# A 512-column matmul form for three projections, and neighbourhood attention over 160 of 256 keys

### What is the reference?

```python
def neighbourhood_attention(q, k, v, rpb):        # 16 heads of 64
    ...
    c0 = jnp.clip(cols - kw // 2, 0, GRID_W - kw)  # GRID_W 64, kw 16; 4 rows
    col_idx = c0[:, None] + jnp.arange(kw)[None, :]
    ...
        s = jnp.einsum('bchd,brckhd->bhcrk', q_row, k_win).astype(jnp.float32) * scale
        ...
        s = s + bias.transpose(0, 2, 1, 3)[None].astype(jnp.float32)
        p = jax.nn.softmax(s.reshape(B, H, GRID_W, kh * kw), axis=-1)
        ...
        return jnp.einsum('bhcrk,brckhd->bchd', p, v_win)

def squared_relu_mlp(h, w1, w2):                  # 1024 -> 4096 -> 1024, twice
    a = jax.nn.relu(h @ w1)
    return (a * a) @ w2

def swiglu(x, w_in, w_out):                       # 1024 -> 2 * 2816 -> 1024, four times
    gate, up = jnp.split(x @ w_in, 2, axis=-1)
    return (jax.nn.silu(gate) * up) @ w_out

q = (x @ w_q)                                     # dilated attention: 1024 -> 3072
```

### What was edited?

The input parts now lie side by side (`in_both`), and the projections ff1 (4 of 16 chunks), fi (4 of 44 chunks) and dq (24 chunks), each with 8 contraction steps a chunk, use the form of 512 and 256 columns. The two halves of a bank are then added: ScalarE copies the upper half to SBUF, VectorE adds the lower one. In fi the gate is Silu on ScalarE rather than Tanh and a VectorE operation. In the neighbourhood attention the 128 queries of a block are 32 columns by 4 rows, so that a block needs 40 columns by 4 rows of keys, 160 of 256; the rest of the probabilities is zeroed once. The key norms move into the stage of the value projection, SP issues the bias loads between weight loads, the masked bias lies in six buffers, and scores use four banks. The transposes and the value matmuls stay as they are. The core of the diff:

```diff
+NA_COLS = 32 + NA_KW // 2
+NA_KEYS = GRID_H * NA_COLS
+NA_FROM = (0, GRID_W - NA_COLS)
...
-        in_hi = sb("in_hi", [P, DC, S], F32R)
-        in_lo = sb("in_lo", [P, DC, S], F32R)
+        in_both = sb("in_both", [P, DC, 2, S], F32R)
+        in_hi, in_lo = in_both[:, :, 0, :], in_both[:, :, 1, :]
...
+                        if name == "na_q" and k + j == 0:
+                            at = CCOL["namask"]
+                            for r in range(GRID_H):
+                                sp.dma_start(na_mask[32 * r:32 * r + 32].rearrange("p (t c) -> p t c", t=2),
+                                             dram["consts"][0:GRID_W, at:at + GRID_W].rearrange("(t p) c -> p t c", t=2)
+                                             ).then_inc(mask_landed, 16)
+                        if name == "na_k" and k + j < 5:
+                            heads = [k + j]
+                        elif name == "out_o" and k + j == 7:
+                            heads = range(5, NA_HEADS)
+                        else:
+                            heads = []
+                        for h in heads:
+                            if h >= 2:
+                                sp.wait_ge(bias_masked, h - 1)
+                            for r in range(GRID_H):
+                                at = (GRID_H - 1 - r) * GRID_W
+                                sp.dma_start(na_stage[h % 2][32 * r:32 * r + 32].rearrange("p (t k) -> p t k", t=2),
+                                             dram["rpb"][h, :, at:at + S].rearrange("(t p) k -> p t k", t=2)
+                                             ).then_inc(bias_landed[h % 2], 16)
...
+                    if whole:
+                        return halves(b, hi, lo, in_both[:, k], start, stop)
                     if src is acts and m < m_n - 1:
                         return halves(b, hi, lo, act_both[:, first_k + k], start, stop)
...
+                        if name in BIAS0 and s >= BIAS_BANKS[name]:
+                            pe.wait_ge(biased, BIAS0[name] + s - BIAS_BANKS[name] + 1)
...
+            def na_spread(i):
+                if i >= 2:
+                    pe.wait_ge(vec_normed, PAIR0["na"] + i - 1)
+                spread_pair("na", i, 4 + i % 2)
+            def in_values(i):
+                for c in ((13, 14), (15,), ())[min(i, 2)]:
+                    vec_sum_of("na", c)
+                if i == 4:
+                    pe.wait_ge(vec_rstd, ONCE["na"])
+                    pe.wait_ge(heads_wide_ready, 1)
+                    na_spread(0)
+                    na_spread(1)
+                if i == 6:
+                    na_spread(2)
+                    na_spread(3)
+            project_tokens("na_v", within=in_values)
...
+                if h == 0:
+                    pe.wait_ge(vec_normed, PAIR0["na"] + 4)
+                if h == 2:
+                    pe.wait_ge(acc_free, ACC0["na_v"] + 4)
+                for t in range(2):
+                    keys = half(h, 8).rearrange("p (r c) -> p r c", r=GRID_H)[:, :, NA_FROM[t]:NA_FROM[t] + NA_COLS]
+                    mm = nc.tensor.matmul(pt[:, NA_BANK[h % 4], t * S:t * S + NA_KEYS], half(h, 0)[:, t * P:t * P + P], keys,
+                                          start=True, stop=True)
+                return mm
...
-                    m0 = ACC0[f"ff1_{l}{h}"]
+                    name = f"ff1_{l}{h}"
+                    r0 = HALF0[name]
+                    def relu_half(m):
+                        if not isinstance(m.i, int) or m.base + r0 >= 2:
+                            act.wait_ge(relu_ready, m.shift(r0)(-1))
+                        nc.scalar.activation(act_c[m.base % 2], pt[:, m.base % 4, S:2 * S], ACT.Copy
+                                             ).then_inc(half_copied, 1)
...
-            def na_bias_load(h):
-                if h >= 2:
-                    act.wait_ge(biased, h - 1)
-                for t in range(2):
-                    for r2 in range(2):
-                        r = 2 * t + r2
-                        at = (GRID_H - 1 - r) * GRID_W
-                        act.dma_start(na_bias[h % 2][64 * r2:64 * r2 + 64, t * S:t * S + S],
-                                      dram["rpb"][h, :, at:at + S]).then_inc(bias_landed[h % 2], 16)
-            na_bias_load(0)
-            na_bias_load(1)
-            attend("na", NA_HEADS, exps_biased, 512, out_64("na"), bias_load=na_bias_load)
...
+                a0 = ACT0[f"fi{l}{f}"]
+                def half(m):
+                    p = Pos(m.base // 2, m.i, m.per // 2)
+                    if m.base % 2 == 1:
+                        act.wait_ge(act_ready, p.shift(a0)(-1))
+                    nc.scalar.activation((act_c if m.base % 2 else act_b)[p.base % 2], pt[:, m.base % 4, S:2 * S],
+                                         ACT.Copy).then_inc(half_copied, 1)
                 def after(m):
-                    half_m = Pos(m.base // 2, m.i, m.per // 2)
+                    p = Pos(m.base // 2, m.i, m.per // 2)
                     if m.base % 2 == 0:
-                        act.wait_ge(unit_used, m.shift(UNIT0[f"fi{l}{f}"])(1))
-                        nc.scalar.activation(act_a[half_m.base % 2], pt[:, m.base % 4, 0:S], ACT.Tanh, scale=0.5
-                                             ).then_inc(tanh_ready, 1)
+                        act.wait_ge(acc_free, m.shift(m0)(1))
+                        nc.scalar.activation(act_a[p.base % 2], act_b[p.base % 2], ACT.Silu).then_inc(silu_ready, 1)
                     else:
-                        act.wait_ge(acc_free, m.shift(m0)(1))
-                        nc.scalar.activation(act_hi[:, half_m(), :], act_c[half_m.base % 2], ACT.Copy
-                                             ).then_inc(act_hi_ready, 1)
-                units(f"fi{l}{f}", after=after)
+                        act.wait_ge(up_ready, p.shift(q0)(1))
...
+            def query_half(m):
+                nc.scalar.activation(big[:, m(), :], pt[:, m.base % 4, S:2 * S], ACT.Copy).then_inc(half_copied, 1)
+            units("dq", before=query_half)
...
-                    ts = slice(t * S, t * S + S)
-                    e = v.scalar_tensor_tensor(out=na_sums[h % 2][:, ts], in0=pt[:, h % 2, ts],
-                                               scalar=q_rstd[:, t, h:h + 1], in1=na_bias[h % 2][:, ts],
+                    ts = slice(t * NA_KEYS, t * NA_KEYS + NA_KEYS)
+                    e = v.scalar_tensor_tensor(out=na_sums[h % 2][:, ts], in0=pt[:, NA_BANK[h % 4], t * S:t * S + NA_KEYS],
+                                               scalar=q_rstd[:, t, h:h + 1],
+                                               in1=na_bias[h % 6][:, ts],
                                                op0=ALU.mult, op1=ALU.add)
                 e.then_inc(biased, 1)
                 dve.wait_ge(biased, BIAS0["na"] + h + 1)
                 return v.tensor_reduce(nmax[h % 2], na_sums[h % 2].rearrange("p (t k) -> p t k", t=2), AX.X,
                                        ALU.max, negate=True)
...
+                        t = act_c[m.base % 2]
+                        dve.wait_ge(half_copied, m.shift(h0)(1))
+                        v.tensor_tensor(t, pt[:, m.base % 4, 0:S], t, ALU.add).then_inc(acc_free, 1)
                         if m.base == 0 and isinstance(m.i, int) and h == 0:
                             rms_reciprocal(f"ff{l}")
                         dve.wait_ge(act_ready, m.shift(a0)(-1))
-                        v.scalar_tensor_tensor(out=act_a[m.base % 2], in0=pt[:, m.base % 4, 0:S], scalar=0.0,
-                                               in1=rstd, op0=ALU.max, op1=ALU.mult).then_inc(acc_free, 1)
+                        dve.wait_ge(acc_free, m.shift(m0)(1))
+                        v.scalar_tensor_tensor(out=act_a[m.base % 2], in0=t, scalar=0.0,
...
-            units("na_q", after=scaled_to(big, 0, "mix1"))
+            def columns_first(v):
+                return v.rearrange("p (r t c) -> p t r c", r=GRID_H, t=2)
+            def na_queries(m):
+                if m.base == 0:
+                    rms_reciprocal("mix1")
+                v.tensor_tensor(big[:, m.base, :].rearrange("p (t r c) -> p t r c", t=2, r=GRID_H),
+                                columns_first(pt[:, m.base % 4, 0:S]), columns_first(rstd), ALU.mult).then_inc(acc_free, 1)
+            units("na_q", after=na_queries)
             units("na_k", after=scaled_to(big, 8, None))
             columns("mix1", 3)
-            tokens("na_v", chunks(big, 16, 8), 1024, between=lambda: vec_reciprocal("na", HEADS))
-            def na_norms(s):
-                if s == 0 or (s % 4 == 1 and s < 12):
-                    i = (s + 3) // 4
-                    norm_pair("na", i, 8, 2 + i, gain("nak"))
-            attend("na", NA_HEADS, maxes_na, norms_full, out_64("na"), first=na_norms)
+            def key_norms(q):
+                if q in (5, 7):
+                    for i in (q - 5, q - 4):
+                        norm_pair("na", i, 8, 4 + i % 2, gain("nak"))
```

(130 more changed lines are left out.)

25 lines of the change are left out of this document (12 added, 13 removed).

### What did one profiled run look like?

How to read it: one execution, slowest core, us unless ns; L and a number is a source line. 1 busy time by engine, 2 the same in 40 slices (tenths; PEclk the granted TensorE clock), 3 DMA queues, 4 the chain that set the end, 5 groups by cost and what they waited for, 6 DMA issues and landing times.

```text
span 2030.9 us, 35838 instructions
## 1 busy us (share of the span) xinstructions
PE 1928.4 (95%) x13254; PEld 1762.5 (87%) x13254; DVE 1271.5 (63%) x1820; ACT 1014.3 (50%) x1549; POOL 525.7 (26%) x503
## 2 busy tenths in 40 slices
PE   7889999999889999999998989999999999879998
PEld 6756999989549899999988879998999899669997
DVE  6747575575576665655566876556555665966555
ACT  4345554444355544455546746544455443546553
POOL 1122162540123362402212132212022120631212
PEclk9989999999789999999998989999999999989999
DMA  6412356555414365555653536563655555025562
GB/s 234 142 31 83 115 176 187 181 186 164 135 52 155 105 187 187 184 183 182 204 176 117 176 105 188 183 213 113 203 183 194 182 167 167 1 73 160 182 213 78
DMA packets 86448, 312.13 MB, mean 154 GB/s; under 512 B 10048, under 2 KB 15296, under 8 KB 86080
## 3 DMA queue, kind: packets, MB, share of 16 engines
q1 hardware_dynamic: 80928, 304.75, 47.2%
q10 hardware_dynamic: 5408, 5.84, 1.0%
HBM read 309.50 MB, written 1.05 MB: 153 GB/s over the span
## 4 chain that ended last, share of the span: by engine, by line
PE 86%; DVE 8%; ACT 2%; issue 2%; POOL 1%; ACTq 0%; DMA 0%; SPq 0%; DVEq 0%; POOLq 0%
PE pt L397 17%; PE pt L398 17%; PE pt L399 17%; PE pt L403 15%; PE pt L404 8%; DVE w_lo L1408 1%; PE pt L488 1%; PE pt L492 1%; PE pt L490 1%; PE pt L604 1%; DVE scr L1582 1%; PE pt L623 1%; PE pt L613 1%; PE pt L741 1%; PE pt L530 1%
## 5 line engine op out<-in xcount | busy, mean ns | idle before, releaser
L1408 DVE TENSOR_TENSOR w_lo<-raw,w_hi 128x1024 fp32r<-128x1024 f32 (+2 forms) x548 | 706.7, 1291 | 472.6 <-ACT w_hi L941 470.2
L941 ACT ACTIVATE w_hi<-raw 128x1024 fp32r<-128x1024 f32 (+2 forms) x548 | 599.7, 1097 | 714.7 <-PE pt L399 422.2
L397 PE MATMUL pt<-in_hi,w_hi 128*128 128x256 f32 x2688 | 769.6, 286 | 31.4 <-issue 15.6
L398 PE MATMUL pt<-in_lo,w_hi 128*128 128x256 f32 x2688 | 765.6, 285 | 0.0
L399 PE MATMUL pt<-in_hi,w_lo 128*128 128x256 f32 x2688 | 765.3, 285 | 0.0
L397 PEld LDWEIGHTS pt<-in_hi,w_hi 128*128 128x128 f32 x2688 | 520.2, 194 | 35.5 <-issue 34.9
L398 PEld LDWEIGHTS pt<-in_lo,w_hi 128*128 128x128 f32 x2688 | 520.3, 194 | 0.2
L399 PEld LDWEIGHTS pt<-in_hi,w_lo 128*128 128x128 f32 x2688 | 520.0, 193 | 0.0
L403 PE MATMUL pt<-act_both,w_hi 128*128 128x512 f32 x1414 | 504.1, 401 | 6.9 <-POOL act_both L1998 5.1
L404 PE MATMUL pt<-act_both,w_lo 128*128 128x256 f32 x1414 | 397.5, 281 | 0.0
L403 PEld LDWEIGHTS pt<-act_both,w_hi 128*128 128x128 f32 x1414 | 267.1, 189 | 74.6 <-POOL act_both L1998 6.7
(11 more groups left out here) (233 smaller groups left out, 2026.5 us busy)
## 6 DMA issues: line engine op xcount, KB each, us to landing
raw<-in_fi SPq DMA_DIRECT2D x176, 512.0 KB, 3.5
raw<-in_ff SPq DMA_DIRECT2D x128, 512.0 KB, 3.5
raw<-in_fo SPq DMA_DIRECT2D x64, 704.0 KB, 4.1
raw<-in_dq SPq DMA_DIRECT2D x24, 512.0 KB, 4.2
raw<-in_mq SPq DMA_DIRECT2D x16, 512.0 KB, 3.7
raw<-in_mo SPq DMA_DIRECT2D x16, 512.0 KB, 4.2
raw<-in_rg_u SPq DMA_DIRECT2D x10, 512.0 KB, 3.4
raw<-in_rg_y SPq DMA_DIRECT2D x10, 512.0 KB, 4.0
```

The source lines that it names most:

```text
L397: nc.tensor.matmul(o, lhs_hi, rhs_hi, start=start, stop=False)
L398: nc.tensor.matmul(o, lhs_hi, rhs_lo, start=False, stop=False)
L941: nc.scalar.activation(w_hi[:, u.slot(), w], raw[:, u.slot(), w], ACT.Copy).then_inc(hi_split, 1)
L1408: v.tensor_tensor(w_lo[:, u.slot(), w], raw[:, u.slot(), w], w_hi[:, u.slot(), w].bitcast(F32), ALU.subtract).then_inc(lo_split, 1)
```

### How fast was the old version?

| what | before |
|---|---|
| median of three runs | 2032.96 us |
| the profiled execution | 2032.73 us, span 2030.9 us |
| mean granted TensorE clock | 0.967 |
| TensorE matmul, weight load | 1928.4 us (95%), 1762.5 us (87%) |
| VectorE, ScalarE, GpSimd | 1271.5, 1014.3, 525.7 us |
| the chain that ended last, by engine | PE 86%, DVE 8%, ACT 2%, issue 2%, POOL 1% |

### Did it help?

The kernel now needs 1.3% less time.

The changed kernel takes 2006.55 us (median of four runs, 2004.09 to 2007.73) against 2033.58 us beside it: a ratio of 0.9867, 95% interval 0.9853 to 0.9881, 27 us less. The span of the profiled execution is 2005.9 us.

What follows compares the result with a forecast made beforehand. The prediction took TensorE to bound the changed projections, and the slow first heads of the attention, with VectorE and ScalarE limiting later heads. Its terms, 17 us from the projections and 10 from the attention, gave 2006 us, range 1994 to 2016.

Steps and rivals of the forecast that it cites:

- 10 us to the attention: Neighbourhood attention: its 66 us stretch was put at 10 us less.
- 17 to the 512-column form: Projections ff1, fi and dq: 2112 contraction steps, each 8 ns shorter, were to give 17 us less.
- The step of the projections: ff1, fi, dq: 359 ns for three matmuls against 349 for two, same 768 columns; 8 ns taken as gain.
- the forecast 1.5 us: dq: its share of the 17 us, from 24 x 8 steps each 8 ns shorter.
- The extra copies and additions: Changed projections: the added work lands on engines with over a third of their time free, so should cost nothing.
- the slow heads: First attention heads, at about half the later matmul rate: scores from 2.00 to 1.25 us, some 5 us over six or seven.
- the later heads: Attention heads after the slow ones: limited by VectorE and ScalarE, which lose elements and 21 us of idle time behind issuing.
- Moving the key norms ahead: Start of the attention: saves a few microseconds of filling, part of which the value projection pays.
- The way to slower: Two-hop bank emptying delays weight splits; TensorE waits 25 ns in each of 2112 steps: 53 us lost, about 2059 us; slower 0.05.

### Why was the prediction right in its total and wrong in its split?

The forecast was 2006 us, and 2006.55 was measured. That the total came out so closely is in part luck: the forecast gave 10 us to the attention and 17 to the 512-column form, and by the stages of the two profiled executions these two misses cancel, 16 us and 9. The main cause of the 27 us is two parts of about equal size, the attention's and the form's: with the attention's part alone the kernel took 2019.85 us and with the 512-column form alone 2020.31, against 2031.78 before, ratios of 0.9944 and 0.9940, 11 and 12 us, each known to about 4 us. By these runs the form falls short of its 17 us, while the attention's excess over 10 is not clear of the noise. In the two profiled executions 16 us lie in the attention with its projections (154.5 to 138.3 us), 9 in fi, 3 in dq and the dilated attention, and ff1 with its ff2 loses 3.

**The step of the projections was to be 8 ns shorter: nearly.** 835 matmuls of three a step in 100 us of fi were 359 ns; after, 568 of two a step are 352: 7 ns. TensorE was the limit in fi, as forecast, and fi gave 9.4 us in its four blocks. In dq the forecast 1.5 us did not show: it took 69.1 us before and 69.2 after.

**The extra copies and additions were to cost nothing: this step failed, in one place.** Alone, the form gave 12 us of the forecast 17; in the changed kernel the stages that it touches, dq and the dilated attention among them, are 9 us shorter. In fi nothing was lost, although ScalarE went from 58 to 83 us in 100. In the first ff1 of each MLP the loop from VectorE through ScalarE to GpSimd has little to spare: it starts 14 us after the first matmul and has to catch up. VectorE's relu now reads two operands from SBUF and took 0.73 us instead of 0.42 beside GpSimd's square; VectorE's weight split behind it came later, at the same time as GpSimd's subtraction, which took 1.81 us instead of 1.47. A chunk of the loop took 2.59 us instead of 2.25, so the ff2 behind it waited and took 99.4 us instead of 90.4 in the two MLPs, more than the 5.8 us that ff1 gave. With ff1 alone in the old form the ff2 took 45.2 us each again and the kernel 2002.62 us. A share of busy time over a stretch (a third free) did not show that. The Trainium skill, "SBUF — State Buffer", section "Who interferes with whom", says that a VectorE instruction with two SBUF inputs contends with a GpSimd instruction that reads SBUF, that this contention is an exclusive lock, and that the order of issue decides which of the two waits. By that rule the relu, once its operand had moved from PSUM to SBUF, would be held by the square that GpSimd began just before it, and the trace agrees: it took 0.31 us longer, beside the same square of 0.61 us. By the same rule the weight split, which has two SBUF inputs in both kernels, would hold the subtraction, and the trace agrees: the subtraction ended 0.6 us after the split with the old form and with the new one.

**The attention was to give 10 us: too low for the profiled execution (16), right within the interval of the measured 11.** The forecast named the limits, TensorE in the slow heads, and VectorE and ScalarE, with its issuing, in the later ones. They hold. At the lower clock a head fell from 4.9 to 4.3 us, at full clock from 3.5 to 2.5. But with some 5 of its 10 us in the slow heads and a few in the filling, it left the later heads little, and the term was too small there: from the first value matmul to the output projection the profiled executions took 56.4 us before and 36.5 after. The later heads needed both halves of the change: with 160 keys alone a head at full clock stayed at 3.47 us, held by four DMA issues between two Exp on ScalarE (2.4 us), and the kernel gained 8 us, in the slow heads at the start and in a full clock that came back earlier; with the loads alone moved to SP a head took 3.29 us, held by VectorE, and the kernel gained 4 us. The whole attention part gave 11 us, no more than these 8 and 4 together; that both halves are needed shows in the time of a head, not in the kernel's. With the loads back on ScalarE in the changed kernel it took 2016.87 us, 10 us more, partly by heads of 2.8 us, partly because the first values came 6.5 us later, and partly by a lower clock that lasted longer. On the issuing, the Trainium skill, "Perfetto Trace Analysis", section "DMA Instruction — HWDGE (DVE, Sync)", has the sequencer free for its next instruction only when the descriptors have been generated and its semaphore increments made; by that, an Exp behind a load on the same engine waits for the issue. The trace agrees: one load on ScalarE's queue took 0.47 us and three 1.91, and the Exp followed at their end.

**Moving the key norms ahead was to save filling, "part of which the value projection pays": the sign was missed.** From the last matmul of the value projection (na_v) to the first value matmul it is 12.3 us instead of 20.7, a gain of 8.4; the value projection took 12.1 us more. TensorE stops in the middle of na_v for VectorE's reciprocal, and the clock falls; the matmuls of the key norms, which lie there now, take 3.0 and 2.0 us of it. TensorE's timeline of the changed kernel there:

```profile
526.23 0.39 PE L528 MATMUL pt<-w_hi,in_both 128*128 128x512 f32 x1
526.46 0.39 PE L530 MATMUL pt<-w_hi,in_both 128*128 128x512 f32 x1
526.68 0.39 PE L532 MATMUL pt<-w_lo,in_both 128*128 128x512 f32 x1
530.00 3.00 PE L598 MATMUL pt<-scr,spare 16*128 16x256 f32 x8 [2.93 <-DVE scr L1551]
532.93 0.80 PE L528 MATMUL pt<-w_hi,in_both 128*128 128x512 f32 x1
533.52 0.63 PE L530 MATMUL pt<-w_hi,in_both 128*128 128x512 f32 x1
533.95 0.63 PE L532 MATMUL pt<-w_lo,in_both 128*128 128x512 f32 x1
```

After 2.93 us without work the same matmuls follow each other every 0.43 us instead of 0.23 (granted clock 0.50 from 533 to 537 us, 1.2 of 2.4 GHz). No run moved the norms back alone, so what this order costs in all is read from the stages, not measured.

**The way to slower**, splits held back until TensorE waits 25 ns in every step, did not come: fi has no gap. The waits that came sit at the start of ff2 instead.

### What carries over to other kernels?

Before work is added to an engine "with time to spare", look at the loops between engines in each stage: the slack that counts is that of the loop which is catching up, and moving an operand from PSUM to SBUF can make an operation wait for an engine that it never names, and pass the delay on to the operations behind it. A DMA issued by a computing engine costs that engine its issue time between two operations; give it to an idle queue, and expect the gain only when the engine next in line gets faster too. Work that is moved forward into a stage that TensorE fills is not free: a wait there costs its length and the clock behind it.

### What was not expected of the hardware?

- At equal counts of matmuls the attention of the same code ran at a mean granted clock of 0.78 in one kernel's profiled execution and 0.89 in another's, and its stage took 142.5 and 138.3 us: such a stage can't be compared to a few microseconds from one profile each.
- In ff2 of the changed kernel two waits of TensorE add up to 2.8 us, but the stage is 4.3 us longer. The clock behind the waits accounts for the rest: from 326 to 330 us the granted clock is 0.51 and 0.64, in a stage that ran at 1.00 before, which is an estimated 1.7 us (2.0 x 0.49 + 2.0 x 0.36):

```profile
322.00:326.00 4.00, 1.18 (x6) 0.55 (x5) 2.09 (x2) 0.98 (x2) 3.58 (x3) 1.00 0.72 224
326.00:328.00 2.00, 2.00 (x7) 1.71 (x8) 0.95 (x3) 1.06 (x1) 0.00 (x0) 0.51 0.73 211
328.00:330.00 2.00, 2.00 (x9) 1.68 (x9) 1.12 (x1) 0.00 (x0) 0.00 (x0) 0.64 0.19 74
```
